# RWKV mixer: transposed 32x32 blocks of keys, rates and values put into token rows by DMAs in place of ScalarE copies

### Which function is being tuned?

```python
def _rwkv7_scan(r, w, k, v, a_, b_):
    """S_t = S_{t-1} (diag(w_t) + a_t^T b_t) + v_t^T k_t,  y_t = S_t r_t."""
    def step(state, inp):
        rt, wt, kt, vt, at, bt = inp
        sa = jnp.einsum('bhvk,bhk->bhv', state, at)
        state = state * wt[:, :, None, :] + sa[..., None] * bt[:, :, None, :] + vt[..., None] * kt[:, :, None, :]
        y = jnp.einsum('bhvk,bhk->bhv', state, rt)
        return state, y
```

### What does the change do?

`swapped` on ScalarE is gone. SyncE issues, for each of the three tensors of each unit, eight DMAs from the half of `branch_a` to the row tile; each moves 32 partitions x 8 blocks x 32 float32 (128 bytes). What waited for ScalarE's copies waits for the DMAs' semaphores: the transpose that reuses the half, the chain's first matmuls, the gates. SyncE's loads of weights, one list in the kernel before, are placed in rounds among these DMAs.

```diff
--- before.py
+++ after.py
@@ -816,11 +816,13 @@
         v, k_bar, b_bar = (sb(f"r_{n}") for n in ("v", "kbar", "bbar"))
         MIDS, NEXTS = QP * (CH + 1), QP * CH
         a_prev, small, up_own = several("r_aprev", 3), several("r_small", 3, (P, 2 * (MIDS + NEXTS) + N)), sb("r_up_own", (P, QP, P))
-        k_tok, b_tok, v_tok, ka = (several(f"r_{n}", 2, (P, N, C)) for n in ("kt", "bt", "vt", "ka"))
+        k_rows, b_rows, v_rows = (several(f"r_{n}", 2) for n in ("kt", "bt", "vt"))
+        k_tok, b_tok, v_tok = ([x[:].rearrange("p (b t) -> p b t", b=N) for x in two] for two in (k_rows, b_rows, v_rows))
+        ka = several("r_ka", 2, (P, N, C))
         below_t, prod = sb("r_belowT", (P, N, C)), sb("r_prod", (P, N, BASE // 2))
         solve_t = several("r_solveT", 2, (P, N, C))
         base_t, inv, invT, prod_last = (sb(f"r_{n}", (P, N, BASE)) for n in ("baseT", "inv", "invT", "prod_last"))
-        turned_ = [branch_a[:, n * HALF:(n + 1) * HALF].rearrange("p (b o t) -> p b o t", b=N, o=2) for n in range(2)]
+        staged = [branch_a[:, n * HALF:(n + 1) * HALF] for n in range(2)]
         own_scores = sb("r_own_scores", (P, 4 * QP, C))
         half_par, rest_par = sb("r_half_par", (P, RWKV_PAIRS, 4)), sb("r_rest_par", (P, RWKV_PAIRS, 2))
         z, uu, faded = (sb(f"r_{n}", (P, QP, C)) for n in ("z", "u", "faded"))
@@ -840,7 +842,7 @@
         wh, wl = ({n: Steps(nc, sems, f"{x}_w_{n}", ["0", "1"]) for n in "kv"} for x in ("act", "dve"))
         dv = Steps(nc, sems, "dve_value", ["v"])
         pi = Steps(nc, sems, "pe_inverse", ["scores_b", "prod1", "scores_k", "inv1", "prod2", "inv2", "prod3", "inv3", "prod4", "inv4", "corner", "upper"])
-        ai = Steps(nc, sems, "act_inverse", ["prod1", "prod2", "k_tok", "prod3", "b_tok", "prod4", "v_tok", "corner", "upper"])
+        ai = Steps(nc, sems, "act_inverse", ["prod1", "prod2", "prod3", "prod4", "corner", "upper"])
         di = Steps(nc, sems, "dve_inverse", ["scores_b", "odd0", "odd1", "inv0", "inv1", "invT1", "scores_k", "k_turn", "inv2", "invT2", "b_turn", "v_turn", "inv3", "invT3",
                                              "inv4", "invT4", "upper", "lower"])
         pc = Steps(nc, sems, "pe_chain", [f"{x}{c}" for c in chunks for x in "zus"])
@@ -848,7 +850,6 @@
         afade = Steps(nc, sems, "act_faded", [f"{h}.{c}" for h in range(QUARTERS) for c in chunks if (h, c) != (QUARTERS - 1, CH - 1)])
         dstart = Steps(nc, sems, "dve_start", ["start"])
         dc = Steps(nc, sems, "dve_chain", [f"{x}{c}" for c in chunks for x in "us"])
-        swap = Steps(nc, sems, "act_swap", ["0", "1", "2"])
         po, ao = Steps(nc, sems, "pe_own", ["scores"]), Steps(nc, sems, "act_own", ["up"])
         do = Steps(nc, sems, "dve_own", [f"carry{h}" for h in range(1, QUARTERS)] + ["rk", "r_up"])
         dov, dos = Steps(nc, sems, "dve_own_v", ["v"]), Steps(nc, sems, "dve_own_scores", ["scores"])
@@ -858,6 +859,9 @@
         gate_ring = Ring(nc, sems, "w_gates", d["w_gates"], GATE_BLOCKS, (work, spare))
         gate_banks = (K_BANK, L_BANK) * 2
         gates_of = lambda u: [(n, r) for n, (unit, r) in enumerate(GATE_ROUNDS) if unit == u - UNITS]
+        by_half = lambda x: x[:].rearrange("p (b o t) -> p b o t", b=N, o=2)
+        rows_in = {n: [sem(f"r_{n}_rows_in{i}") for i in range(2)] for n in "kbv"}
+        rows_count = lambda u: 128 * (u // 2 + 1)
         zeroed, cleared, half_pars = sem("r_zeroed"), sem("r_cleared"), sem("r_half_pars")
         ZEROED, CLEARED = 5, 9
         w_halves = (slice(0, KT // 2), slice(KT // 2, KT))
@@ -914,29 +918,70 @@
 
         @block.sync
         def _(sp):
-            for q in range(QUADS):
-                if q >= 2:
-                    sp.wait_ge(pl.sem, pl.count("a", QUARTERS * (q - 2) + QUARTERS - 1))
-                if q:
+            def load_raw(n, q, j):
+                sp.dma_start(w_raw[j], d[f"w_rwkv_{n}"][QP * q + j]).then_inc(w_in[j], 16)
+
+            def lora(u):
+                q = u // QUARTERS
+
+                def second_rank():
+                    if q >= 2:
+                        sp.wait_ge(pl.sem, pl.count("a", QUARTERS * (q - 2) + QUARTERS - 1))
                     sp.dma_start(lora2[q % 2][:], d["rwkv_lora2"][pairs_of(q)].rearrange("j p t -> p j t")).then_inc(lora2_in[q % 2], 16)
-                for n, before, back in (("k", "v", 1), ("v", "k", 0)):
-                    for j in js:
-                        if q < back:
-                            continue
-                        sp.wait_ge(wl[before].sem, wl[before].count("1", QP * (q - back) + j))
-                        sp.dma_start(w_raw[j], d[f"w_rwkv_{n}"][QP * q + j]).then_inc(w_in[j], 16)
-            for n in range(len(GATE_BLOCKS)):
-                if n < 2:
-
+
+                def values_weights():
+                    sp.wait_ge(wl["k"].sem, wl["k"].count("1", QP * q))
+                    load_raw("v", q, 0)
+                return _rounds(*([] if u % QUARTERS else ([(0, second_rank)] if q else []) + [(K_SPLITS[0] + 1, values_weights)]))
+
+            def front(u):
+                q = u // QUARTERS
+
+                def values_weights():
+                    sp.wait_ge(wl["k"].sem, wl["k"].count("1", QP * q + 1))
+                    load_raw("v", q, 1)
+                return _rounds(*([] if u % QUARTERS else [(K_SPLITS[1] + 1, values_weights)]))
+
+            def value(u):
+                q = u // QUARTERS
+
+                def keys_weights(j):
+                    sp.wait_ge(wl["v"].sem, wl["v"].count("1", QP * q + j))
+                    load_raw("k", q + 1, j)
+                return _rounds(*([] if u % QUARTERS or q == QUADS - 1 else [(r + 1, lambda j=j: keys_weights(j)) for j, r in enumerate(V_SPLITS)]))
+
+            def inverse(u):
+                i = u % 2
+
+                def moved(name, out, n):
+                    sp.wait_ge(di.sem, di.count(f"{name}_turn", u))
+                    if u >= 2:
+                        sp.wait_ge(pc.sem, pc.count(f"s{CH - 1}", u - 2))
+                    for hd in ab:
+                        for half in ab:
+                            for o in ab:
+                                sp.dma_start(by_half(out)[group(2 * hd + o), :, half, :],
+                                             by_half(staged[n % 2])[group(2 * hd + half), :, o, :]).then_inc(rows_in[name][i], 16)
+                return _rounds((5, lambda: moved("k", k_rows[i], 0)), (6, lambda: moved("b", b_rows[i], 1)), (7, lambda: moved("v", v_rows[i], 2)))
+
+            def gates(u):
+                def first_tile():
                     sp.wait_ge(df.sem, df.count("norm_inv", LAST_U))
                     sp.wait_ge(do.sem, do.count("r_up", QUADS - 1))
                     for x in wl.values():
                         sp.wait_ge(x.sem, x.count("1", RWKV_PAIRS - 1))
-                    if n == 1:
-                        sp.wait_ge(di.sem, di.count("scores_b", LAST_U))
-                else:
+                    gate_ring.load(sp, 0)
+
+                def second_tile():
+                    sp.wait_ge(di.sem, di.count("scores_b", LAST_U))
+                    gate_ring.load(sp, 1)
+
+                def later_tile(n):
                     sp.wait_ge(pg.sem, pg.count(GATE_BLOCKS[n - 2]))
-                gate_ring.load(sp, n)
+                    gate_ring.load(sp, n)
+                at = {LAST_U - 1: ((0, first_tile), (2, second_tile), (8, lambda: later_tile(2)), (11, lambda: later_tile(3)))}
+                return _rounds(*at.get(u, ()))
+            _walk((inverse, 1), (front, 2), (value, 2), (lora, 3), (gates, 0))
 
         @block.tensor
         def _(pe):
@@ -1095,7 +1140,7 @@
                     now = state[c % 2]
                     if c == 0:
                         pe.wait_ge(di.sem, di.count("scores_k", u))
-                        pe.wait_ge(ai.sem, ai.count("v_tok", u))
+                        pe.wait_ge(rows_in["v"][i], rows_count(u))
                     def from_values(j):
                         for hd in ab:
                             hs = head(hd)
@@ -1137,6 +1182,9 @@
                         pe.wait_ge(dc.sem, dc.count(f"u{c}", u))
                         mm = output(1, state[c % 2])
                     else:
+                        if c == 0:
+                            pe.wait_ge(rows_in["k"][i], rows_count(u))
+                            pe.wait_ge(rows_in["b"][i], rows_count(u))
                         from_keys(c, 0)
                         pe.wait_ge(dc.sem, dc.count(f"u{c}", u))
                         for j in js:
@@ -1282,19 +1330,6 @@
                         op = A(rest["v"][:, pair_cols(j)], V_BANK[:, pair_cols(j)], ACT.Copy, scale=rest_par[:, QP * q + j, 1:2])
                     op.then_inc(av.step("v_rest"), 1)
 
-                def swapped(name, out, n):
-
-                    act.wait_ge(di.sem, di.count(f"{name[0]}_turn", u))
-                    if u >= 2:
-                        act.wait_ge(pc.sem, pc.count(f"s{CH - 1}", u - 2))
```

(20 more changed lines are left out.)

### What does the profiler show before the change?

One profiled execution on the slowest core, in us unless ns is written; L12 is line 12 of the kernel. 1 busy time (PEld: TensorE's weight loads), 2 busy tenths in 40 slices (PEclk: granted clock), 3 DMA queues, 4 the chain that ended last, 5 costly groups with the idle time before them and its releaser, 6 DMA issues. The chain is left out here.

```text
span 1019.7 us, 36700 instructions; the slowest of 8 cores (990.5 to 1019.7 us)
## 1 busy us (share of the span) xinstructions
PE 926.5 (91%) x16525; PEld 759.2 (74%) x16525; DVE 558.4 (55%) x1314; ACT 491.3 (48%) x1142; POOL 66.9 (7%) x61
## 2 busy tenths in 40 slices
PE   4999999986999998999999999899997998879897
PEld 3887888785888887888888888788885554346675
DVE  4855320016645586656675656766563223149997
ACT  6735320024345555555666456744652212147885
POOL 0000000001000000000000000000000000014343
PEclk9999998876778999999999999999995899989999
DMA  9202226302000011000120000000004229988890
GB/s 277 79 1 93 73 83 247 129 1 68 22 3 4 4 50 44 5 3 4 30 65 4 3 4 24 25 4 4 4 5 166 85 84 303 326 304 302 299 345 39
DMA packets 13052, 92.15 MB, mean 90 GB/s; under 512 B 2656, under 2 KB 4320, under 8 KB 8416
## 3 DMA queue, kind: packets, MB, share of 16 engines
q1 hardware_dynamic: 12896, 89.81, 25.9%
HBM read 89.28 MB, written 0.52 MB: 88 GB/s over the span
## 5 line engine op out<-in xcount | busy, mean ns | idle before, releaser
L949 PE MATMUL r_ps<-hT_high,r_w_parts 128*128 128x256 f32 x1024 | 240.2, 310 | 16.1 <-ACT r_work L1228 15.4
L949 PEld LDWEIGHTS r_ps<-hT_high,r_w_parts 128*128 128x128 f32 x1024 | 180.7, 202 | 24.5 <-issue 15.0
L949 PE MATMUL r_ps<-hT_low,r_w_parts 128*128 128x256 f32 x512 | 150.3, 293 | 1.1 <-issue 1.1
L949 PEld LDWEIGHTS r_ps<-hT_low,r_w_parts 128*128 128x128 f32 x512 | 103.8, 203 | 0.0
L1897 DVE TENSOR_TENSOR t_w_low<-w_tail,t_w_high 128x512 fp32r<-128x512 f32 x96 | 92.6, 1033 | 0.1
L1834 ACT ACTIVATE t_w_high<-w_tail 128x512 fp32r<-128x512 f32 x128 | 73.9, 630 | 12.1 <-PE t_ps L1771 10.5
L1523 DVE COPY_PREDICATED r_inv<-c_pair_mask,r_ps 128x128 f32<-128x128 uint32 x64 | 21.2, 331 | 76.6 <-issue 76.6
L1043 PE MATMUL r_ps<-r_inv,r_belowT 32*32 32x16 f32 x4096 | 49.2, 181 | 12.5 <-issue 9.2
L1808 POOL TENSOR_TENSOR t_w_low<-w_tail,t_w_high 128x512 fp32r<-128x512 f32 x32 | 46.6, 1458 | 197.1 <-ACT t_w_high L1834 197.1
L1300 ACT ACTIVATE r_prod<-r_ps 128x128 f32<-128x128 f32 x64 | 17.8, 278 | 83.6 <-PE r_ps L1043 82.2
L1043 PEld LDWEIGHTS r_ps<-r_inv,r_belowT 32*32 32x32 f32 x4096 | 41.9, 106 | 19.3 <-issue 10.5
(11 more groups left out here) (336 smaller groups left out, 2105.9 us busy)
## 6 DMA issues: line engine op xcount, KB each, us to landing
w_tail<-in_w_tail SPq DMA_DIRECT2D x22, 2048.0 KB, 10.2
w_gla<-in_w_gla SPq DMA_DIRECT2D x8, 2048.0 KB, 8.8
x<-in_x SPq DMA_DIRECT2D x8, 512.0 KB, 13.8
r_spare<-in_w_rwkv_k SPq DMA_DIRECT2D x8, 512.0 KB, 3.6
r_spare<-in_w_rwkv_v SPq DMA_DIRECT2D x8, 512.0 KB, 3.6
r_work<-in_w_gates SPq DMA_DIRECT2D x2, 2048.0 KB, 9.3
r_spare<-in_w_gates SPq DMA_DIRECT2D x2, 2048.0 KB, 11.3
w_wa_al<-in_w_wa_al SPq DMA_DIRECT2D x1, 1024.0 KB, 12.5
```

The source lines that it names most:

```text
L949: mm = pe.matmul(out[:, pair_cols(j)], x[:, kt, :], y[:, kt, tok], start=kt + n == 0, stop=kt + n == KT + 1)
```

### How fast was the old version?

| what | us |
|---|---|
| time, median of 3 (lowest, highest) | 1011.53 (1007.73, 1019.64) |
| the profiled execution's own span, slowest core | 1019.7 |
| spans of the 8 cores | 990.5 to 1019.7 |
| TensorE busy (share of the span) | 926.5 (91%) |
| VectorE busy | 558.4 (55%) |
| ScalarE busy | 491.3 (48%) |
| ScalarE, the copies of `swapped`: whole tile, keys / rates / values | 10.1 / 10.2 / 10.1 |
| ScalarE, the same: quarter copies, six groups of 32 | 13.3 each |
| first and last whole-tile copy of the keys start | 277.3, 787.8 |
| DMA packets, and those under 512 bytes | 13052, 2656 |

### What did the forecast say?

TensorE was taken to bound the stage where the change acts. From 1011.5 us, minus 4 for earlier ScalarE copies, plus 5 for VectorE's waits, the forecast was near 1013 us, no change, with a range of 1002 to 1058.

### What happened to the run time?

The kernel now needs 4.0% more time.

The changed kernel took 1055.26 us (1051.49 to 1080.01) against 1011.81 us for the kernel before in the same comparison: a ratio of 1.040, with a 95% interval of 1.034 to 1.047. It is slower.

The account below looks back on a forecast made before the run.

Parts of the forecast that it names:

- a rival near 1060: Pieces at 60 ns or slow descriptors: 10 us a tensor, chain slips 3.2 us per unit; slower by over 1%: chance 0.41.
- TensorE bounds the stage: From 460 to 734 us TensorE is busy 258.6 of 274 us; some 30 us over the stage caps any gain.
- ScalarE's relief is worth little: Removed copies free 6.9 us of ScalarE per unit, 110 us in all, but run in parallel to TensorE.
- the 4 us credited to earlier copies of ScalarE: Gain of 4 us from `prod` copies that stood behind the removed copies on ScalarE.
- A tensor's rows land 5.5 to 6 us after its transpose: Per tensor, 2,048 pieces of 128 bytes take 3.2 us; with issue and landing about 5.5 to 6.
- 25 ns a piece: Estimated DMA time per 128-byte piece, 128 pieces on each of 16 DMA engines: 3.2 us per tensor.
- The values' transpose is over just before VectorE is needed again: On VectorE, the wait ends near 520.5, the transpose by 521.2, before the chain's next step at 521.97.
- The 0.3 us a unit charged for such splits: Charge where a weight split or load stands in the way: 5 us in all, last unit's queueing included.
- The values' rows have until the next unit: The values' rows have until 535 in the unit read, enough even at twice the time.

### Why the prediction came out as it did

Forecast was 1013 us, no change, with a range of 1002 to 1058 and a rival near 1060. Measured were 1055.3 us, ratio 1.040 (1.034 to 1.047). The sum missed by 42 us; the range holds the time, by 3 us, only because it was drawn wide towards the rival, and that is no merit of the sum. What happened is what the rival described, a values' transpose that comes too late for the chain, though not for the reason that it put first.

**Main cause.** SyncE issues DMAs one at a time, at 0.585 us or more each and 0.7 to 0.9 as a mean of eight, so the eight DMAs of the keys take 5.6 to 7.3 us before the last is on its way. The transpose of the values on VectorE writes where the keys were staged and must wait for them: 81 us of waiting in the stage (the 15 steps from the first to the last transpose of the keys), 5 us a unit, with the chain's `u`, a product that each chunk of the recurrence needs, behind it in VectorE's order. TensorE's wait for `u` went from 3 to 22 us on one core, as much as its idle time grew there. That this wait makes the loss, and not the traffic, is shown by two kernels: with DMAs for the keys only the stage stayed at 539 us (changed 540, before 502 to 504), with DMAs for rates and values only it was 507 us and the time 1.005 of before (0.999 to 1.012). Taking this wait away alone, by a tile of their own for the values, brings back only a third, since the same serial issue then makes the values' rows late for the chain; with that put right too, by the order of the DMAs, the stage is 508 us.

- *TensorE bounds the stage, and ScalarE's relief is worth little.* Right, and even the 4 us credited to earlier copies of ScalarE are not seen: with 100 us less ScalarE work and both new waits taken away, the stage was still 5.6 us longer than before.
- *A tensor's rows land 5.5 to 6 us after its transpose.* This is the step that failed. Its largest term was 25 ns a piece, 3.2 us in all, and the issue and the landing were left as a remainder of 2.3 to 2.8 us. Measured: 12.6 ns a piece, and 8.2 us as a mean (7.1 to 9.6 in the 16 units of one core) from the end of the keys' transpose to the start of the values', of which 5.6 to 7.3 are issue. The 25 ns came from packets of 400 bytes as a mean at the kernel's start, over a fifth of them larger than 512 bytes, and not from pieces of 128 bytes. Splitting each DMA in two left the issue at 0.60 us and took the kernel to 1281 us, so it is the count of DMAs that costs, not pieces or bytes.
- *The values' transpose is over just before VectorE is needed again, so the wait is absorbed.* The slack, 4.7 us from where that transpose used to start to the chain's `u`, was read without a line that stands between them in VectorE's order in that very unit, a split of weights:

```profile
520.76 1.29 DVE L1356 TENSOR_TENSOR r_w_parts<-r_spare,r_w_parts 128x512 fp32r<-128x512 f32 x2 [2.83 <-ACT r_w_parts L1202]
```

A transpose that ends at 521.2 would push this split, and `u` behind it, to about 522.4 (an estimate from its 1.29 us), past the 521.97 at which `u` started, so the margin of 0.8 us was none even at 6 us. The 0.3 us a unit charged for such splits were too little, and at 8.2 us the transpose is late without them.

- *The values' rows have until the next unit, enough at twice the time.* Wrong by a second serial count: the values are the last of 24 issues, which end 18.7 us after the first of them on one core; the time was counted as for eight. The changed kernel hid this, since TensorE waited only up to 4.7 us for them. With the first wait taken away (a tile of their own for the values) it came out, 4 to 12 us by core, and the stage only fell from 540 to 528 us. With the values' DMAs put ahead of the rates' as well it fell to 508 us as a mean of eight cores, on another chip.
- *The sum had no term for the clock.* TensorE's mean granted clock in the stage fell from about 0.96 to 0.93 of its 2.4 GHz (a mean over time at its two levels, 1.2 and 2.4 GHz), and the same matmuls took 13.8 us more, on top of 22.8 us more idle time. In the kernels without the two waits it is back at 0.97 as a mean of eight cores, with the DMAs still running. The Trainium skill ("TensorE: Matmul & The Clock Gate", "What's actually happening") says that the throttled state is the default and that activity releases it, and the traces agree: as means of eight cores the stage has 31 us idle at a clock of 0.97 before, 46 at 0.95 with the values' own tile, 51 at 0.92 with the change, 77 at 0.88 with the values' DMAs issued by ScalarE, and 219 at 0.81 with each DMA in two.
- *The rival: 10 us a tensor, 3.2 us lost in each unit, 1060 us.* Close in its numbers: 8.2 us, and 36.6 / 15 = 2.4 us a step. In part that is luck. It put first that a piece costs 60 ns, where 12.6 were measured, and second that descriptors are slow to generate, which fits the 0.6 us of an issue, though an issue of half the pieces is no shorter. And of the 2.4 us only 1.5 are idle time of TensorE; the other 0.9 are the clock, which it did not have.

The Trainium skill ("DMA: Bandwidth & Descriptors", "Issuing engines are not separate DMA queues") says that issuing from several engines only saves the sequencer's time to initiate a DMA, "which is usually small relative to the DMA itself". Here one issue of 0.6 us is the smaller part beside the 2.3 us in which a DMA lands, but eight landings overlap and eight issues do not: on one core they take 5.6 to 7.3 us, and the values' transpose starts 1.4 to 3.8 us behind them, so the issue is the larger part. What it saves on one engine it takes from the other: with a tile of their own for the values and their DMAs issued by ScalarE the kernel took 1.107 times the time before (1.098 to 1.116), as eight issues held ScalarE for 5.85 us in the unit read, ahead of the chain's copies. The same page ("Why small descriptors are slow (HBM only)") has it that transfers within SBUF are spared the penalty of small pieces. The measurement agrees only in part: a piece costs no more than 12.6 ns, but 128 bytes in 12.6 ns are 10 GB/s for a DMA engine, half of the 20 GB/s of the stage's 4 KB packets in the kernel before (0.2 us each, an estimate from its 2217 packets and its share of 5.5%).

What stays open: the last 5 to 6 us of the stage, in the kernel with values first as in the one with DMAs for rates and values only. TensorE's idle time that the trace puts down to no wait is 12.6 us before as a mean of eight cores, 18.6 in the former and 17.0 in the latter, so it is there that the rest is lost; what makes it is not shown. Nor is it shown where the kernel with values first loses the rest of the 13.6 us by which its spans on cores 4 to 7 are longer than before. Whether the moving pieces or SyncE's new order of weight loads have a part was not tried alone.

### What carries over to other kernels?

Price a DMA of many small pieces by the number of DMAs that its engine must issue one after another, here 0.6 to 0.9 us each, before the bytes; and for each consumer count all issues that stand ahead of its own in that list. A staging buffer shared by two tensors turns such a delay into a wait of the engine that refills it, and of all that stands behind in its order. When one wait is taken away and only part of the time comes back, look for the next user of the same serial engine: here the order of the list alone took the stage from 528 to 508 us.

### What did the runs show of the hardware?

- The issue of one DMA of 256 pieces holds SyncE's queue for 585 ns at the least, 595 to 612 as a median and up to 2.3 us; one of 128 pieces takes the same, 602 ns; on ScalarE it is 592 at the least and 619 as a median. The Trainium skill ("DMA: Bandwidth & Descriptors", "Anatomy of one DMA — SWDGE (gpsimd) path") puts the dispatch at some 50 ns and descriptor generation at a small extra, for DMAs issued from GpSimd; for these, issued by SyncE and ScalarE, the measured 0.6 us decides.
- While ScalarE issues, it computes nothing: it stood idle for 5.76 us behind eight DMAs.
- Moving 98,304 pieces of 128 bytes within SBUF beside the matmuls took 12.6 ns of a DMA engine each, and with no wait for rows left the stage was at most 6 us longer than the 502 before.
